# Every second weight load of the second SwiGLU moved from SyncE's DMA queue to GpSimd's

## The diff under test

SyncE issues the even tiles 2, 4, ... 32 of the second SwiGLU, behind the four tiles of `out_w` as before. GpSimd issues the odd tiles 3, 5, ... 31, behind its small load of the final gain. Each tile keeps its raw buffer, its semaphore and the wait ahead of its load.

```diff
--- before.py
+++ after.py
@@ -351,28 +351,39 @@
         def last_part(part):
             return part == len(FIRST_PARTS) - 1
 
+        def columns(w, col, width=PAIR):
+            return w.rearrange("(k p) f -> p k f", p=P)[:, :, col:col + width]
+
+        def rows(w, chunk):
+            return w.rearrange("(c p) d -> p c d", p=P)[:, chunk:chunk + 2, :]
+
+        def ffn_tile(n, w_in, w_out):
+            kind, g = pair_kind(n)
+            if kind == "down":
+                return rows(w_out, 2 * g), 2
+            return columns(w_in, g * PAIR + (F if kind == "up" else 0)), KD
+
+        def wait_late(queue, n):
+
+            late = n - N_FFN2 - EARLY2
+            if late >= RAW2:
+                queue.wait_ge(weights_split, n - RAW2 + 1)
+                return
+            queue.wait_ge(key_ready, 6)
+            used = late - LATE2 + 1
+            if used == 4:
+                queue.wait_ge(mixed_ready, 2)
+            else:
+                wait(queue, output_done, used)
+
         block = ctx.enter_context(nc.Block())
 
         @block.sync
         def _(sp):
-            def columns(w, col, width=PAIR):
-                return w.rearrange("(k p) f -> p k f", p=P)[:, :, col:col + width]
-
-            def rows(w, chunk):
-                return w.rearrange("(c p) d -> p c d", p=P)[:, chunk:chunk + 2, :]
-
             def load(n, src, chunks):
                 dst, loaded, _ = raw_of(n)
-                late = n - N_FFN2 - EARLY2
-                if late >= RAW2:
-                    sp.wait_ge(weights_split, n - RAW2 + 1)
-                elif late >= 0:
-                    sp.wait_ge(key_ready, 6)
-                    used = late - LATE2 + 1
-                    if used == 4:
-                        sp.wait_ge(mixed_ready, 2)
-                    else:
-                        wait(sp, output_done, used)
+                if n >= N_FFN2 + EARLY2:
+                    wait_late(sp, n)
                 else:
                     wait(sp, weights_split, n - 1)
                 sp.dma_start(dst.rearrange("p (c f) -> p c f", c=chunks), src).then_inc(loaded, 16)
@@ -381,11 +392,7 @@
                 sp.dma_start(xt[:, k, :], xt_in[k * P:(k + 1) * P, :]).then_inc(x_loaded[k], 16)
 
             def load_ffn(base, n, w_in, w_out):
-                kind, g = pair_kind(n)
-                if kind == "down":
-                    load(base + n, rows(w_out, 2 * g), 2)
-                else:
-                    load(base + n, columns(w_in, g * PAIR + (F if kind == "up" else 0)), KD)
+                load(base + n, *ffn_tile(n, w_in, w_out))
 
             def load_first(part):
                 ks, cols = first_part(part)
@@ -414,7 +421,7 @@
             sp.wait_ge(key_ready, 6)
             for i, chunk in enumerate(OUT_CHUNKS):
                 sp.dma_start(out_w[i][:, :, :], rows(wm_out, chunk)).then_inc(out_w_loaded[i], 16)
-            for n in range(EARLY2, 3 * GROUPS):
+            for n in range(EARLY2, 3 * GROUPS, 2):
                 load_ffn(N_FFN2, n, w2_in, w2_out)
             sp.wait_ge(out_ready, 1)
             sp.dma_start(out[:, BANK:], x_out[:, BANK:]).then_inc(out_stored, 16)
@@ -451,6 +458,11 @@
             pool.memset(decay_q[:, :], 1.0).then_inc(queries_cleared, 1)
             pool.wait_ge(key_taken, 6)
             pool.dma_start(gain_final[:, :], gain_in).then_inc(gain_loaded, 16)
+            for n in range(EARLY2 + 1, 3 * GROUPS, 2):
+                dst, loaded, _ = raw_of(N_FFN2 + n)
+                src, chunks = ffn_tile(n, w2_in, w2_out)
+                wait_late(pool, N_FFN2 + n)
+                pool.dma_start(dst.rearrange("p (c f) -> p c f", c=chunks), src).then_inc(loaded, 16)
 
         @block.scalar
         def _(act):
```

## What the kernel has to compute

```python
def _swiglu(h, w_in, w_out):
    gate, up = jnp.split(h @ w_in, 2, axis=-1)
    return (jax.nn.silu(gate) * up) @ w_out

x = x + 0.5 * _swiglu(_rmsnorm(x, norm_ffn1[l]), w_ffn1_in[l], w_ffn1_out[l])
x = x + _hybrid_mixer(_rmsnorm(x, norm_mix[l]), w_mix_in[l], b_forget[l], w_pool[l],
                      pool_scale[l], conv_w[l], w_mix_out[l])
x = x + 0.5 * _swiglu(_rmsnorm(x, norm_ffn2[l]), w_ffn2_in[l], w_ffn2_out[l])
return _rmsnorm(x, norm_final)
```

## Baseline

| | before |
|---|---|
| median of 3 runs | 1011.24 us (1010.37 to 1011.3) |
| profiled execution, span | 1009.1 us (slowest of 8 cores, 1002.9 to 1009.1) |
| TensorE matmul busy | 986.4 us (98%) |
| VectorE busy | 546.9 us (54%) |
| ScalarE busy | 294.2 us (29%) |
| GpSimd busy | 7.3 us (1%) |
| SyncE's DMA queue (q1) | 88.41 MB, 28.2% of 16 engines' span |
| GpSimd's DMA queue (q0) | 0.73 MB, 0.2% |

### One profiled run, no edit

The page is one execution under the profiler, slowest core; times in us unless marked ns, Lnnn a source line. Parts: engine busy times, 40 slices in busy tenths (PEclk is TensorE's granted clock), DMA queues, the critical chain, the costliest instruction groups (busy, mean ns, idle before and its releaser), DMA issues.

```text
span 1009.1 us, 11310 instructions; the slowest of 8 cores (1002.9 to 1009.1 us)
## 1 busy us (share of the span) xinstructions
PE 986.4 (98%) x4930; PEld 834.2 (83%) x4930; DVE 546.9 (54%) x538; ACT 294.2 (29%) x293; POOL 7.3 (1%) x21
## 2 busy tenths in 40 slices
PE   8999999999999999999999999999999999999886
PEld 6788888888888888888888888888889998769885
DVE  5563633536236254263352633625856785889776
ACT  5431112011102021020201111102444634686654
POOL 0000000000000000000000000000020000000000
PEclk9999999999999999999999999999999999999999
DMA  8221210302102112021030210301202430699991
GB/s 259 76 84 43 84 42 1 126 1 67 59 1 91 35 35 91 1 83 42 1 125 1 84 42 1 110 15 44 84 9 58 152 120 7 217 300 303 295 314 73
DMA packets 65394, 90.13 MB, mean 89 GB/s; under 512 B 1760, under 2 KB 57120, under 8 KB 65344
## 3 DMA queue, kind: packets, MB, share of 16 engines
q1 hardware_dynamic: 64848, 88.41, 28.2%
q0 software_dynamic: 352, 0.73, 0.2%
q10 hardware_dynamic: 144, 0.26, 0.1%
HBM read 88.87 MB, written 0.52 MB: 89 GB/s over the span
## 4 chain that ended last, share of the span: by engine, by line
PE 84%; DMA 8%; DVE 4%; issue 1%; ACT 1%; SPq 1%; ACTq 0%; DVEq 0%
PE ps L1258 80%; DMA raw<-in_w_in 7%; DMA raw<-in_w_out 2%; DVE w_cols L789 1%; PE ps L1421 1%; DVE pt L789 1%; PE ps L1485 0%; SPq L381 0%; PE ps L1423 0%; PE ps L1284 0%; DVE minus_max L1087 0%; PE ps L1506 0%; DVE w_b L789 0%; PE ps L1487 0%; DVE y_parts L783 0%
## 5 line engine op out<-in xcount | busy, mean ns | idle before, releaser
L1258 PE MATMUL ps<-xg,w_a 128*128 128x512 f32 x1248 | 289.1, 390 | 2.2 <-DVE xg L792 2.2
L1258 PEld LDWEIGHTS ps<-xg,w_a 128*128 128x128 f32 x1248 | 233.8, 188 | 51.4 <-DVE xg L792 3.0
L1258 PE MATMUL ps<-xg,w_b 128*128 128x512 f32 x1056 | 245.4, 391 | 2.0 <-DVE w_b L789 2.0
L1258 PEld LDWEIGHTS ps<-xg,w_b 128*128 128x128 f32 x1056 | 199.1, 189 | 44.2 <-DVE w_b L789 2.4
L1258 PE MATMUL ps<-hid,w_o 128*128 128x512 f32 x960 | 219.2, 389 | 0.0
L1258 PEld LDWEIGHTS ps<-hid,w_o 128*128 128x128 f32 x960 | 180.2, 188 | 37.4
L783 DVE TENSOR_TENSOR tmp<-ps,r_rows 128x1024 f32<-128x1024 f32 x44 | 53.9, 1224 | 262.0 <-PE ps L1258 261.9
L863 DVE SCALAR_TENSOR_TENSOR xt<-ps,xt 128x1024 f32<-128x1024 f32 x88 | 106.4, 1221 | 44.0 <-PE ps L1258 44.0
L458 ACT ACTIVATE hid<-tmp 128x1024 fp32r<-128x1024 f32 x22 | 23.3, 1060 | 226.7 <-DVE tmp L783 226.7
L500 ACT ACTIVATE tmp<-tmp 128x1024 f32<-128x1024 f32 x22 | 23.3, 1060 | 188.3 <-DVE tmp L783 188.3
L783 DVE TENSOR_TENSOR tmp<-tmp 128x1024 f32<-128x1024 f32 x44 | 53.9, 1225 | 25.5 <-ACT tmp L500 24.8
(11 more groups left out here) (175 smaller groups left out, 692.8 us busy)
## 6 DMA issues: line engine op xcount, KB each, us to landing
raw<-in_w_in SPq DMA_DIRECT2D x43, 1024.0 KB, 13.1
raw<-in_w_out SPq DMA_DIRECT2D x22, 1024.0 KB, 9.0
raw<-in_wm_in SPq DMA_DIRECT2D x9, 1024.0 KB, 5.7
out_w<-in_wm_out SPq DMA_DIRECT2D x4, 1024.0 KB, 12.7
xt<-in_xt SPq DMA_DIRECT2D x7, 512.0 KB, 12.4
raw<-in_wm_in SPq DMA_DIRECT2D x1, 1056.0 KB, 5.6
xt<-in_xt SPq DMA_DIRECT2D x2, 256.0 KB, 4.4
raw<-in_w_in SPq DMA_DIRECT2D x2, 256.0 KB, 5.7
```

The lines of the kernel that those rows point to most:

```text
L1258: ins = pe.matmul(dst, w_of(a, k), x_of(b, k), start=first and k == ks[0] and (a, b) == PASSES[0], stop=last and k == ks[-1] and (a, b) == ...
```

## On the chip

New time over old: 1.0067, so slower.

The kernel is slower: 1017.73 us (median of 4 runs, 1016.83 to 1018.38) against 1010.91 us (median of 4 runs, 1010.37 to 1011.3), a ratio of 1.0067 with a 95% interval of 1.0051 to 1.0083. The loss is 6.8 us. The profiled execution took 1018.22 us; its slowest core, core 0, has a span of 1016.3 us, and core 0 of the kernel before has 1008.9 us.

A forecast was written before the change was run, and what follows sets the result against it. The prediction took DMA transfers, not issuing, to bound the kernel. The start delay was to be swallowed and the tail to add about 2.4 us, less slack 1.8 us, giving 1013.0 us, range 1004 to 1025 us.

The forecast's parts named there:

- The transfers are the limit, and a second queue adds no engine: From 940 to 980 us the sixteen DMA engines are full; the 35 MB stream should still end near 985 us.
- four to five other loads in flight: In the 940 to 980 us stretch, inferred from a load landing 16.0 us after issue, at 3.5 us per 1 MB.
- GpSimd's issuing does not bind: In the split stream, a GpSimd call took 0.57 us; ten times that is near the 7 us allowed per load.
- Equal shares, so a load and its neighbour land together: In the split stream, both queues draw equally on the same 16 engines, so only the landing order of neighbouring tiles moves.
- The tail costs 2.4 us, as tiles 29 and 30 land together at 984.2 us: At the end, tile 29 lands later than 981.4 us; the sigmoid starts near 988.5 instead of 986.07 us: about +2.4 us.
- The start is delayed by about 3 us, which the DMA-bound stretch swallows: At the start, GpSimd's first three loads compete with output-projection weights, holding back the first splits about 3 us, later absorbed.
- 10 us later, near 891 us: At the start, the predicted delay and landing time of tile 2, as GpSimd's first three loads compete with output-projection weights.
- Two queues may feed the engines better: Rival for 1 KB pieces, 940 us to the tail: about 6 us to win, giving 1005 us; chance of faster 0.3.

## Afterwards

### Why the prediction had the direction right and the size wrong

The forecast was slower by 1.8 us; it is slower by 6.8 us (1017.73 against 1010.91 us, 0.67%). The second SwiGLU uses its 33 weight tiles of 1 MB in the order of their numbers, and each is split into a high and a low part before TensorE can use it. The main cause of the outcome is that two queues on the same DMA engines deliver these tiles out of the order in which they are used. The run that shows it has the same tiles on the same two queues, with GpSimd held back: it issues a tile only when SyncE's tile five places earlier has landed, and its first two only when output-projection weights have. It is slower than the kernel before by only 0.24% (0.08 to 0.41). The start gives the smaller part: with tiles 3 to 11 alone on GpSimd's queue the kernel is slower by 0.26% (-0.01 to 0.54). With the odd tiles from 13 on alone on it, and the start as before, it is slower by 0.86% (0.55 to 1.16), but there the DMA engines of every core also slowed down near 915 us (136 GB/s for 5 us on core 7, at a full DMA share), which the change does not show and which has no known cause.

**"The transfers are the limit, and a second queue adds no engine": held.** The stream of tiles ended at 985.3 us on core 0, 2.2 us before the 987.5 us of the kernel before. (The forecast read four to five other loads in flight from 16.0 us at 3.5 us each; that is 4.6 with the load itself, so three to four others. Nothing hangs on it.) The Trainium skill says as much, on the page "DMA: Bandwidth & Descriptors", section "Issuing engines are not separate DMA queues": transfers started by the scalar, sync or gpsimd engine run on the same 16 DMA engines and interleave, so that starting them from several engines saves only the sequencer's time. The trace agrees: the DMA share was 0.98 to 1.00 from 900 to 980 us with two queues, as with one.

**"GpSimd's issuing does not bind": held.** An issue took 0.70 us for a tile of 4 KB rows and 0.88 to 0.92 us for one of 1 KB pieces, and with the whole stream issued by GpSimd the kernel was faster than before (ratio 0.9950, 0.9907 to 0.9993).

**"Equal shares, so a load and its neighbour land together": this is the step that failed.** The shares (packets, MB, share of 16 engines' time) are near one half only in the mean. The DMA view of the kernel after, core 0, in three windows, 905 to 916, 946 to 958 and 966 to 973 us:

```profile
q1 hardware_dynamic: 1487, 2.22, 67.6%
q0 software_dynamic: 272, 1.05, 31.7%
...
q0 software_dynamic: 537, 2.07, 50.4%
q1 hardware_dynamic: 932, 1.67, 47.1%
...
q0 software_dynamic: 420, 1.60, 65.8%
q1 hardware_dynamic: 497, 0.70, 31.4%
```

In the first GpSimd's queue (q0) had one tile in flight, in the others one or two; in the last it moved more than twice the bytes of SyncE's (q1), whose tile 24 was overdue by then. From 880 to 980 us it had 44.2% and SyncE's 54.2%.

But equal shares would not be equal turns either. GpSimd issues an odd tile when its raw buffer is free, with one or two of its own ahead of it; it landed 11.4 to 12.0 us later (mean of a core). SyncE's even tiles stood three or four deep, behind one another, and landed 17.8 to 22.4 us after issue. In the kernel before one queue made every tile wait its turn, 15 us each. There, too, the raw buffer of tile 13 was free long before its turn (tile 3 was split at 887.9 us, and tile 13 issued at 906.1 us), and that wait was what kept the order. With the change, the shortage of bandwidth falls on one of the two queues for the most part: GpSimd's is filled from what it needs last, and SyncE's is short of what it needs first. On core 0 tile 24 landed at 972.5 us instead of 960.5, with tiles 25, 27 and 29 already there, and TensorE stood idle for 4.8 us in one piece.

The Trainium skill's rule on sharing is on the page "DMA: Bandwidth & Descriptors", section "Queues, rings and completion order": a DMA engine goes round-robin between the queue rows that have work, a packet at a time. By the packets that the profile counts the trace does not show equal turns: 537 against 932 where the time was shared 50.4 to 47.1%, and 420 against 497 where it was 65.8 to 31.4%. Whether the page's packet is one of these, or several pieces of 1 KB together, no run here shows.

**"The tail costs 2.4 us, as tiles 29 and 30 land together at 984.2 us": did not happen.** Tile 29 landed at 970.0 and tile 30 at 982.8 us, and neither was waited for: tile 30 was split at 989.0 us. The end was set by TensorE's work behind tile 24, 12 us late, and no longer by the last loads. The 1.8 us of the forecast was thus a right sign from a wrong place, and that it came out with the right sign is luck.

**"The start is delayed by about 3 us, which the DMA-bound stretch swallows": too small a delay, swallowed for the most part.** "10 us later, near 891 us" takes tile 2 to have landed near 881 us. On core 6 of the kernel before, from which the forecast read its rows, it landed at 886.7 us, so that 10 us later would be near 897; on core 0 it landed at 896.9 instead of 884.1 us. GpSimd's tiles 3, 5 and 7 were in flight beside it until 879.4, 885.6 and 890.6 us. Its split came 10.9 us late (897.0 for 886.1 us). VectorE makes the low parts of tiles 2 and 3 before it updates `x_own`, the core's own rows of `x`, for which TensorE waits, and so TensorE stood idle for 12.3 us, up to 904.1 us. With tiles 3 to 11 alone moved to GpSimd's queue the kernel took a ratio of 1.0026 (0.9999 to 1.0054). In that run TensorE was full from 920 us on, where it had been held by the loads before: late at the start, it meets a stream that is ahead of it. In the full change the same holds on core 6, where TensorE was full from 920 to 1000 us and whose span is 1007.8 us for 1009.1 before; core 0, with the same late start and the wait for tile 24, has 1016.3 us for 1008.9. A core with a long first hole and no second one, core 3, has 1011.8 us for 1005.8. The time of the kernel is that of its slowest core, and those, cores 0 and 7, had both holes.

**"Two queues may feed the engines better": true of the rate, useless to the time.** From 880 to 980 us the change moved 313 GB/s against 300 to 303 GB/s. The gain has another likely source than the number of queues, since GpSimd's queue alone reached 324 GB/s. Its packets are of 4 KB also where the pieces are of 1 KB (8395 packets for 32.43 MB, against 22699 for 30.03 MB). On SyncE's queue of the kernel before (core 0, 880 to 980 us) a packet of 1 KB took 54 ns and one of 4 KB 205 ns in the mean, so four small ones take 216 ns, 5% more than one large; on GpSimd's queue alone one of 4 KB took 197 ns. By these numbers the size of the packets is a part of the gain, and the rest is open. The page "Perfetto Trace Analysis" of the Trainium skill, section "DMA Optimizations", holds larger transfers to be the first remedy for a kernel bound by DMA, and balancing between issuing engines to be of use where descriptor generation is the bottleneck. This case agrees with the second: issuing was no bottleneck, and spreading it gained nothing. No run here changed the size of the transfers.

### What to carry to other kernels

A queue is also an ordering: where tiles are used in a fixed order and the DMA engines are full, one queue, as in these runs, lands them in the order of issue, and a second queue gives a share of the bandwidth to whatever has a free buffer. Before splitting a stream, look in the timeline at what a transfer waits for: if it is its turn behind other transfers and not the issue, as here, a second queue is likely to change only who is late. If two queues are wanted, bound how far either may run ahead, by a wait on the other's landings, and count the time between landing and first use of each tile: where some tiles lie ready and others are waited for, the order is wrong. Look, too, at what stands behind a late tile in an engine's program: here the addition to `x_own` did not need tile 2 and waited for it on VectorE.

### What the runs showed that was not expected

- The software queue is not the slower one. With the whole stream on it, 324 GB/s against 300 GB/s in the stretch of 880 to 980 us, and 0.50% off the kernel's time (0.07 to 0.93).
- GpSimd's queue moved tiles of 1 KB pieces in packets of 4 KB (4432 packets for 16.46 MB over the whole kernel), SyncE's in packets of 1 KB.
- Time in flight says little: tiles that took 22 to 26 us from issue to landing (mean of a core) went with a faster kernel in one queue, and even tiles that took 18 to 22 us with a slower one in two.
- An issue on SyncE took long while its earlier tiles were in flight: up to 18.3 us on core 0 with the change and up to 9.7 us in the kernel before, where one on GpSimd took 0.7 to 0.9 us. SyncE's tile 24 had its raw buffer at 941.8 us and was issued at 946.3 us, behind the issue of tile 22, which took 9.5 us.
- TensorE's granted clock was 0.85 and then 0.81 of full in the two windows after 880 us on core 0; with the kernel before it was 1.00 in both on this core. Between the two levels of 2.4 and 1.2 GHz that is 13.6 us at the lower one, and for most of it TensorE stood idle, up to 904.1 us. So this clock cost little.
